# GpSimd's share of a DeltaNet recurrence tile, moved behind VectorE's convolution taps

**Profile.** One profiled execution on the slowest core, in us unless ns is written; L12 is line 12 of the kernel. 1 busy time (PEld: TensorE's weight loads), 2 busy tenths in 40 slices (PEclk: granted clock), 3 DMA queues, 4 the chain that ended last, 5 costly groups with the idle time before them and its releaser, 6 DMA issues. The chain is left out here.

```text
span 2150.8 us, 23929 instructions
## 1 busy us (share of the span) xinstructions
PE 1657.1 (77%) x9061; PEld 854.7 (40%) x9061; DVE 1300.7 (60%) x2109; ACT 436.3 (20%) x1158; POOL 683.9 (32%) x571
## 2 busy tenths in 40 slices
PE   4699977797989866777777066888985399999980
PEld 2344333232323214666666043445542233333330
DVE  4999989889889846767764554567665111111117
ACT  2200000000000024344433002334330011111111
POOL 1245546454556533323323000000000344434413
PEclk9799966998999968888888557999996599999995
DMA  8688999999999992011100625111000899999857
GB/s 300 213 287 319 422 418 414 422 420 421 419 422 423 422 399 98 26 40 34 31 11 16 199 67 183 50 34 41 25 25 20 349 351 392 407 423 394 326 158 273
DMA packets 132103, 521.06 MB, mean 242 GB/s; under 512 B 27499, under 2 KB 49323, under 8 KB 88190
## 3 DMA queue, kind: packets, MB, share of 16 engines
q0 software_dynamic: 63792, 416.02, 48.1%
q1 hardware_dynamic: 67942, 103.46, 14.1%
q10 hardware_dynamic: 256, 0.07, 0.0%
HBM read 551.46 MB, written 52.89 MB: 281 GB/s over the span
## 5 line engine op out<-in xcount | busy, mean ns | idle before, releaser
L477 DVE TENSOR_TENSOR ram<-ram 128x2048 f32<-128x2048 f32 x128 | 293.1, 2291 | 74.4 <-DMA ram<-in_cache_k,pd_pages 71.2
L574 PE MATMUL ps<-ram 128*128 128x512 f32 (+1 forms) x768 | 307.6, 554 | 0.0
L484 DVE TENSOR_REDUCE ram<-ram 128x32 f32<-128x2048 f32 x128 | 291.5, 2278 | 0.0
L340 POOL DMA_INDIRECT ram<-in_cache_k,pd_pages x128 | 166.9, 1304 | 305.9 <-DVE ram L484 281.9
L586 PE MATMUL ps<-ram 128*32 128x512 f32 x1024 | 164.9, 736 | 98.9 <-DMA ram<-in_cache_v,pd_pages 90.3
L347 POOL DMA_INDIRECT ram<-in_cache_v,pd_pages x128 | 206.4, 1612 | 107.5 <-PE ps L586 51.4
L574 PEld LDWEIGHTS ps<-ram 128*128 128x128 f32 x768 | 146.6, 213 | 172.4 <-issue 172.4
L572 PE MATMUL ps<-ram 128*128 128x512 f32 x384 | 178.1, 618 | 0.0
L2336 PE MATMUL ps<-arena,ex_xT 128*64 128x512 f32 x704 | 156.0, 596 | 0.0
L1732 POOL DMA_DIRECT2D scr_hn<-am_hn x9 | 6.1, 677 | 468.0 <-DVE am_hn L1863 468.0
L399 ACT ACTIVATE ram<-ps 128x512 f32<-128x512 f32 (+1 forms) x75 | 41.0, 547 | 551.9 <-PE ps L574 333.9
(11 more groups left out here) (399 smaller groups left out, 2521.8 us busy)
## 6 DMA issues: line engine op xcount, KB each, us to landing
scr_ys<-ex_y SPq DMA_DIRECT2D x64, 256.0 KB, 7.4
ram<-in_w_in SPq DMA_DIRECT2D x7, 2048.0 KB, 22.0
scr_proj<-ram SPq DMA_DIRECT2D x39, 256.0 KB, 7.2
scr_projT<-ram SPq DMA_DIRECT2D x27, 256.0 KB, 8.4
ram<-scr_projT SPq DMA_DIRECT2D x8, 786.0 KB, 5.0
ram<-in_x SPq DMA_DIRECT2D x9, 512.0 KB, 4.7
x<-scr_proj SPq DMA_DIRECT2D x1, 4608.0 KB
am_x<-in_x SPq DMA_DIRECT2D x9, 512.0 KB, 3.7
```

What stands on the lines that cost most here:

```text
L340: pool.indirect_dma_start(out=keys[:, j % RING].rearrange("p a c -> p (a c)"), out_offset=None, in_=A["cache_k"].rearrange("g (l a) c -> ( ...
L477: v.tensor_tensor(keys[:, j % RING], keys[:, j % RING], bc(q[:, b:b + 1, :], P, CHUNK, HW), ALU.mult).then_inc(k_mult, 1)
L484: v.tensor_reduce(s[:, b % 2, CHUNK * i:CHUNK * (i + 1), :], keys[:, j % RING].rearrange("p a (c j) -> p a c j", j=DQ), AX_X, ALU.add).the ...
L574: last = pe.matmul(ps[:, 4 + u % 4, 0:wd], xT[:, t, c * P:(c + 1) * P], w_in[:, n % NW, c, 0:wd], start=(c == 0), stop=(c == KD - 1))
```

**Starting point.**

| | us |
|---|---|
| median of 3 runs | 2153.85 |
| lowest and highest | 2149.81 and 2154.69 |
| the profiled execution, its own time | 2152.9 |
| its span | 2150.8 |
| VectorE busy | 1300.7 (60%) |
| GpSimd busy | 683.9 (32%) |
| ScalarE busy | 436.3 (20%) |
| TensorE busy | 1657.1 (77%) |

**Reference program.**

```python
conv = jax.nn.silu(sum(ext[:, i:i + t] * w_conv[i] for i in range(CONV_W)))    # CONV_W = 4 taps, channels q | k | v
q, k = l2norm(q) * DK ** -0.5, l2norm(k)
def step(S, inp):                                                # one chunk of the sequence
    qi, ki, vi, gi, bi = inp
    G = jnp.cumsum(gi, axis=1)
    decay = jnp.exp(jnp.where(causal, Gh[..., :, None] - Gh[..., None, :], -jnp.inf))
    A = eye + jnp.where(strict, kk * decay * bh[..., :, None], 0.0)
    vb, kb = vi * bi, ki * (bi * jnp.exp(G))
    sol = triangular_solve(A, concatenate([vb, kb]))
    u = sol[..., :DV] - sol[..., DV:] @ S
    o = (qi * jnp.exp(G)) @ S + ((qi @ ki.T) * decay) @ u
    kw = ki * jnp.exp(g_last - Gh)
    return S * jnp.exp(g_last) + kw.T @ u, o
o = rmsnorm(o, w_gnorm) * silu(z)
```

**Change tried.** The masked decay matrix `dtu` becomes the first of the operands. Before `gate_z`, GpSimd waits until the taps of both groups of tile t + 2 are finished. `key_times_beta` stays ahead of that wait. (The last hunk only merges two equal conditions.)

```diff
         def operands(t):
             par = t % 2
             pool.wait_ge(egrow_ready, t + 1)
+            pool.wait_ge(d_ready, t + 1)
+            if t:
+                pool.wait_ge(qk_done, t)
+            pool.tensor_tensor(dtu[:], dt[:], matrix(upper[:]), ALU.mult).then_inc(dtu_ready, 1)
             pool.wait_ge(kb_ready, t + 1)
             if t >= 2:
                 pool.wait_ge(s_ps, t - 1)
             pool.tensor_tensor(vb[:, par], qkv[:, par, 2, :].rearrange("p (h j) -> p h j", h=H), per_head(beta_v, t), ALU.mult).then_inc(vb_ready, 1)
             pool.tensor_tensor(kbg[:, par], kb[:], columns(eg), ALU.mult).then_inc(kbg_ready, 1)
-            pool.wait_ge(d_ready, t + 1)
-            if t:
-                pool.wait_ge(qk_done, t)
-            pool.tensor_tensor(dtu[:], dt[:], matrix(upper[:]), ALU.mult).then_inc(dtu_ready, 1)
             pool.wait_ge(egl_ready, t + 1)
@@
         for t in range(-2, TILES):
             if there(t + 1):
                 key_times_beta(t + 1)
+            if there(t + 2):
+                pool.wait_ge(conv_ready, 2 * (t + 3))
             if there(t):
                 gate_z(t)
             if there(t + 1):
@@
             if n >= 5:
                 masked(t, 5)
-            if n >= 5:
                 merged(t, 5)
```

**Estimate beforehand.** VectorE was taken to bound the middle of each pass. Eight passes, each gaining 5.2 us less 0.5 us of stalls, save 38 us: 2153.85 - 38 is about 2116 us, range 2103 to 2134 us.

**Effect.** The edit saved 1.3% of the run time.

| | before | after |
|---|---|---|
| median of 4 runs, us | 2153.9 | 2123.3 |
| lowest and highest, us | 2149.81 and 2154.69 | 2119.31 and 2132.41 |
| the profiled execution, its span, us | 2150.8 | 2130.3 |
| VectorE busy, us | 1300.7 | 1249.6 |
| GpSimd busy, us | 683.9 | 686.4 |

The medians differ by 30.6 us. The ratio of the two sets of runs is 0.9868 (95% interval 0.9829 to 0.9906), which is 28 us less, in a range of 20 to 37 us. The profiled execution was the slowest of its four, so its span shrank by 20.5 us only.

A forecast was written before the change was run, and what follows sets the result against it.

The forecast's parts named there:

- Eight free taps take about 2.3 us: VectorE's first eight taps: about 2.3 us once GpSimd's run moves behind them, ending at about 978.0 instead of 983.5.
- The last decay comes 5.2 us earlier: ScalarE's last decay, which waited 7.77 us for VectorE, comes at about 980.7 instead of 985.9.
- a chain over ScalarE and TensorE from there to level 5: From the last decay through ScalarE's copies and the products to level 5: keeps its length of 5.9 us.
- the gain of the second group: Second eight taps: 4.14 less 2.3, or 1.8 us, hidden by the chain, so the pass gains about 5.2 us.
- The decay matrix is ready about 2 us before VectorE wants it: GpSimd has it ready near 988.1; VectorE wants it behind level 5, near 990.
- Stalls of VectorE's other SBUF operations: VectorE's other pure SBUF operations, stalled after the move, may cost 0.5 us a pass.
- Eight passes gain 4.7 us each, 38 us: Eight passes have such taps; 8 x (5.2 - 0.5) is 38 us off the kernel's time.
- taps slow for another reason: Taps end where they did, decay matrix 5.2 us behind them, about 1 us waiting per pass: 2162 us; slower, chance 0.06.

**Why the prediction was nearly right, and where it missed.**

The main cause of the 30.6 us is that VectorE's convolution taps, which read two operands from SBUF, no longer run beside GpSimd operations that read SBUF. In a pass the first group of eight taps fell from 8.59 to 2.82 us. Four runs show it. With only the wait added, so that GpSimd holds back its gate operations and operands until the taps are done and the decay matrix keeps its old place, the kernel took 2127.6 us, against 2158.1 for the kernel before on the same chip. With only the decay matrix moved to the front it took 2160.2 us. With the change in place and six unused multiplications put beside the taps it took 2159.2 and eight taps took 9.25 us, though GpSimd finished them in time and idled 5.15 us. With fills of SBUF, which only write, in place of the multiplications it took 2117.7 us, and the taps stayed at 2.83 and 2.31 us. The Trainium skill, "SBUF — State Buffer", section "Who interferes with whom", says that a VectorE instruction with two SBUF inputs contends with a GpSimd instruction that reads SBUF and not with one that only writes it; these traces agree, 9.25 us beside reads and 2.83 us beside fills.

- *Eight free taps take about 2.3 us, and the keys-times-beta operation left ahead covers 0.8 us of them.* Held: 2.82 and 2.31 us.
- *The last decay comes 5.2 us earlier, and a chain over ScalarE and TensorE from there to level 5 hides the gain of the second group.* Held in the main, but the chain did not keep its length. The last decay came 5.0 us earlier in the pass. Level 5, the next step of the inverse, came 6.0 us earlier and not 5.2, as the chain of 5.9 us shrank to 4.9: TensorE's eight products in it took 1.16 us instead of 1.76, and ScalarE reached them 0.3 us sooner. The granted clock over the products was 0.63 of full speed before and 1.00 after; before, TensorE had idled 4.51 us behind the slow taps, some 4 us ahead of them. VectorE now waits 1.41 us for TensorE at level 5, where it waited 0.52. In the run with unused multiplications the second group was free too, 2.31 us, and VectorE waited 1.61 us there.
- *The decay matrix is ready about 2 us before VectorE wants it.* The sign held, the margin was half: 0.96 us, mostly because VectorE reached it sooner by the shorter chain. With the matrix left in its old place, third of the operands, VectorE waited 0.98 us, and the passes still were as long, since its next pure SBUF operation then took 0.42 us instead of 1.45.
- *Stalls of VectorE's other SBUF operations cost about 0.5 us a pass.* One such operation, of 128 x 256, rose from 0.75 to 1.45 us, so 0.7 us. It ends the stretch that the forecast adds up: from there the pass is 5.3 us ahead, against the 4.7 forecast.
- *Eight passes gain 4.7 us each, 38 us.* This is the term that missed: the number of passes that gain in full. The third to the eighth gained 4.53 to 5.65 us each, 30.5 us together. That is the 5.3 us less or plus what 32 matmuls of TensorE at the end of the pass took, 6.42 or 5.33 us in turn instead of 5.70. The second gained only 3.7, and the first was 0.8 us longer. In the first pass the level 1 to 6 work of an earlier tile is missing: the eight taps there fell from 5.60 to 2.31 us, but VectorE then stood idle for 2.57 us for ScalarE's tanh, and for 4.24 us for TensorE's products, for which it had waited 3.99 us before the change already; it took up those products 12.96 us into the pass before and 12.59 us into it after, so the taps hardly set them. The 0.8 us need not be a cost of the change: over six traces this pass took 31.4, 32.2 and 30.8 us without the gain and 32.3, 30.7 and 31.3 us with it. Why the second pass gained less was not looked into. The sum is 33.3 us in the traces of before and after, not 38; with the wait alone the eight passes took 280.6 us, and with the fills 277.7, against 316.3 before and 283.0 after.
- The rest to the median lies outside the recurrence, and no forecast was made for it. The span less the eight passes was 1834.5 to 1840.7 us in three traces without the gain and 1839.1 to 1847.4 in three with it. In it the attention and projection stage took 302.8, 305.0 and 310.5 us without the gain and 305.0, 305.7 and 309.9 with it, at a granted clock of 0.95 or 0.97 in the five traces where it was read. The changed kernel's profiled execution had a long one (7.1 us more than that of before) and a start 4.1 us late. Whether the change costs a few us outside the passes, or whether this is only how executions differ, isn't settled; the interval of the gain, 20 to 37 us, holds both the 33.3 us of the passes and the 30.6 us of the medians.

The time, 2123.3 us against 2116 forecast, lies in the range. Part of that closeness is luck: the last six passes gained 2.3 us more between them than forecast, and the first two 6.5 us less.

The way to a slower time that I had named, taps slow for another reason, did not come about.

**What to carry to other kernels.**

Where a short VectorE operation with two SBUF inputs shows several times its free duration, lay GpSimd's timeline beside it: if GpSimd reads SBUF then, move its work to where VectorE reads PSUM or waits. Price the move by the first instruction that another engine waits for behind the slow group, not by the busy time saved: here 7.6 us less of tap time a pass was worth about 5 us. Count in full only the passes in which that wait is the last one: the first of eight gained nothing here, the second 3.7 us.

**What the runs showed of the hardware.**

- Beside GpSimd's multiplications of 128 x 512, eight taps took 8.59 to 9.25 us, about one per GpSimd operation, against 0.28 us each when free. GpSimd hardly paid: an operand took 1.09 us beside the taps and 1.04 without them. I had not expected so one-sided a split.
- VectorE operations that read one operand from PSUM were not held up: of 128 x 512 they took 0.68 to 0.69 us with GpSimd's reads beside them, as elsewhere.
- In the changed kernel the passes alternate between 35.3 and 36.4 us with the same instructions. The rows of TensorE in two passes running show where: 32 matmuls at the end of the pass take 6.42 or 5.33 us, against 5.70 in each of three passes of before.

```profile
948.94 6.42 PE L1206 MATMUL ps<-ram 128*128 128x128 f32 x32 [2.97 <-DVE ram L1039]
...
985.36 5.33 PE L1206 MATMUL ps<-ram 128*128 128x128 f32 x32 [2.55 <-DVE ram L1039]
```

Those matmuls take 0.27 us each at best and 0.55 at most, the two levels of the clock, 2.4 and 1.2 GHz. The granted clock, as a share of full speed, is 0.57 over the first row's stretch and 0.70 over the second's; TensorE had been idle 2.97 and 2.55 us ahead of them. So the chain through TensorE got its shorter products, but a part of this block still runs at the low level. Why the two lengths take turns stays open.
